# Loading the gate columns of `w_in` from another queue, and doing the gate steps later

## The chip, the cores and the metric

One Trainium2 chip, the same program on all eight of its cores. The metric is the device time in microseconds of the slowest core; the median over runs is given with its lowest and highest. The profile is one execution, recorded on every core; where no core is named, it is the slowest one, core 2.

## The reference, cut to what matters

One layer of a hybrid decoder runs for a prompt of 512 tokens and for 8 samples of 8 new tokens each. `h = RMSNorm(x)` goes through one combined input projection `z = h @ w_in + b_in` with 8208 columns. Among them are the queries, keys and values of the forgetting attention (512 each), eight columns of its forget gate (`a_f`), the queries, keys and values of a matrix memory (512 each), and four columns each of its input and forget gates (`m_i`, `m_f`). The logits of the attention carry a running sum of `log sigmoid(a_f)`, the memory one of `log sigmoid(m_f)`. The sample tokens also attend to 512 past rows per sequence, which a page table finds in `cache_k`, `cache_v` and `cache_logf`:

```python
a_logf = jax.nn.log_sigmoid(af)
cum = jnp.cumsum(a_logf, axis=1)
s = q.k * scale + cum[query] - cum[key]        # causal, then softmax, then times v
```

Behind the three branches (attention, memory, short convolution) come their gated output projections, a convolutional feed-forward block (`w_up`, `w_down`), a gated input embedding and the final norm.

## The kernel before, in words

Each core computes keys, values and gates for all 512 prompt tokens (rotated so that its own 64 come last) and for the 8 tokens of its sample, 520 columns in all, and everything else for its own tokens only. There is no exchange between cores.

The work is a list of **jobs**, one output tile of 128 columns of a weight each; keys and values have two jobs per tile (two halves of 260 tokens). The order is `ak` (8 jobs), `aq` (4), `av` (8), `cc`, `cx`, `cb` (4 each), `gc` (8), `oc` (8), then `mk`, `mq`, `mv`, `mo`, `ga`, `oa`, `gm`, `om`, `wo`, then `ua`/`ub` by turns, `emb`, `down`, `pg`. Every engine walks the same list. Between jobs it runs **steps**, written out by hand with `behind(job, names)` (lines 180 to 255): a step runs on each engine that has a function of that name, right behind its part of that job.

Weights come as **ring blocks** of 1 MB (two tiles, 1024 rows of 1 KB) into a ring of five (`RING`, L623), all from SyncE's queue (SP) and in order. Block n waits until the last job of block n - 5 is done. Block 0 and 1 serve `ak`, 2 and 3 `aq`, 4 and 5 `av`, 6 and 7 `cc`. Small jobs of SP hang behind chosen blocks (`later`).

For precision ScalarE rounds each tile to `w_hi` (L790), three jobs ahead in its program; VectorE, or GpSimd for the first two tiles, takes the remainder `w_lo` or `w_lob` (L1446, L677). TensorE multiplies `w_hi` with `a_hi` and `a_lo` (L1062, L1063) and `w_lo` with `a_hi` (L1066); `aq` and other jobs on own tokens use L1083 and L1088. Results go through four PSUM banks (`SLOTS`), and ScalarE evicts keys and values (L817).

At the start SP loads the 2 MB of `xs` (L562, L564), then `gmix`, then the ring. ScalarE and VectorE normalise, TensorE transposes, and ScalarE evicts eight parts of `a_hi` (L797), rounding tile 0 after the fourth. GpSimd meanwhile issues some twenty small loads on its own queue: the bias and gain rows, and then the sixteen **gate columns** into `ws_in` (L666, L667), each 1024 rows of 32 bytes, and three small biases (`gbias`, L670).

The gate steps follow: `gate_weights` on ScalarE spreads the columns to 96 (`ws`, L880) and rounds them (`ws_hi`, L882); `gate_rest` on GpSimd makes `ws_lo` (L690); both stand behind `ak` job 1. `gates` is 48 matmuls of TensorE (L1148 to L1150) and the copy `gs` (L887) behind job 4, the third `ak` tile; `softplus` (L893 to L895, with two table loads), `forget` (VectorE, L1496 to L1499), `forget_turn` (L1157) and `forget_out` (L899) follow job by job. `turn` 0 behind `cc` 0 waits for `lf_ready` of `forget_out`, and so does `small_rows` on SP. `past` on GpSimd, behind job 3, gathers 4 parts each of `l_past` (L697), `k_c` (L702) and `v_c` (L705), all on its queue, then the two memory states. `ws` and `ws_hi` lie in the memory of `v_t`, so the first value eviction waits for `gates_done`.

## Time and profile before

| | us |
|---|---|
| median of 3 runs (lowest to highest) | 503.19 (501.52 to 505.33) |
| the profiled execution | 496.18 |
| its span (slowest core, core 2) | 494.4 |
| spans of cores 0 to 7 | 492.1, 486.1, 494.4, 485.1, 492.4, 483.9, 493.8, 478.4 |
| TensorE busy | 425.9 (86%) |
| VectorE, ScalarE, GpSimd busy | 231.6, 198.5, 64.9 |
| SP's queue q1 | 87.91 MB, 64.7% of 16 engines |
| GpSimd's queue q0 | 2.95 MB, 3.8% of 16 engines |

A span runs from the first instruction of a core to its last, and the profiled execution lasts 1.8 us more than the longest. PE is TensorE, PEld its weight loads, DVE VectorE, ACT ScalarE, POOL GpSimd. L790 is line 790 of the kernel. A queue's share is the time that its packets took over the time of sixteen engines. In a timeline a row has its start in us, its duration in us, engine, line, operation, what it writes and reads, and in brackets the idle time ahead of it with what ended it.

### The profile page before, as it was taken

To read this page: it belongs to the slowest core of one execution; us is meant where nothing else is said; L and a number is where in the kernel's file an instruction comes from. 1 tells how busy PE (TensorE), PEld (TensorE's weight loads), DVE (VectorE), ACT (ScalarE), POOL (GpSimd) and SP (SyncE) were. 2 spreads that over 40 slices of the span, in tenths; PEclk is the share of its full clock that TensorE was granted. 3 is DMA by queue.
4 is the path that set the end of the run, shared out by engine and by line. 5 is a ranking of instruction groups with operands and counts; after the bars stand their busy time and mean duration, and the time that the engine had idled before them with its cause. 6 is when DMAs were issued, how large, how long until landed. Compare 5 with 4: busy or idle time off the path is not lost.

```text
span 494.4 us, 9203 instructions; the slowest of 8 cores (478.4 to 494.4 us)
## 1 busy us (share of the span) xinstructions
PE 425.9 (86%) x3634; PEld 392.5 (79%) x3634; DVE 231.6 (47%) x566; ACT 198.5 (40%) x423; POOL 64.9 (13%) x97
## 2 busy tenths in 40 slices
PE   2509979999869999999999984799988888899995
PEld 1309969997645849999999883699988788899995
DVE  1405017158853407356363762453778878400044
ACT  4415156278443423345374342516543343211142
POOL 9105730000000000204010000000122212100001
PEclk9999989999858999989999897599999999999999
DMA  8785564676483557742569255799999999999921
GB/s 196 76 138 130 131 184 165 177 166 151 146 260 109 57 141 210 96 50 74 155 176 252 65 138 148 269 276 278 288 282 288 282 291 302 300 274 278 310 92 25
DMA packets 83775, 91.79 MB, mean 186 GB/s; under 512 B 2662, under 2 KB 78691, under 8 KB 83728
## 3 DMA queue, kind: packets, MB, share of 16 engines
q1 hardware_dynamic: 81732, 87.91, 64.7%
q0 software_dynamic: 1712, 2.95, 3.8%
q10 hardware_dynamic: 288, 0.34, 0.6%
q8 instruction: 29, 0.48, 0.4%
q14 instruction: 14, 0.11, 0.1%
HBM read 90.02 MB, written 1.17 MB: 184 GB/s over the span
## 4 chain that ended last, share of the span: by engine, by line
PE 54%; DMA 19%; DVE 11%; ACT 6%; issue 5%; another core or an unknown queue 2%; SPq 1%; ACTq 0%; POOL 0%; DVEq 0%; POOLq 0%
DMA ring<-in_w_in 16%; PE psum L1113 8%; PE psum L1129 8%; PE psum L1062 6%; PE psum L1063 6%; PE psum L1066 6%; PE psum L1083 5%; DVE w_lob L1446 5%; DMA ring<-in_w_up 3%; PE psum L1088 2%; ACT w_hi L790 2%; DVE y_f L1721 1%; PE psum L1239 1%; DVE y_f L1722 1%
## 5 line engine op out<-in xcount | busy, mean ns | idle before, releaser
L790 ACT ACTIVATE w_hi<-ring 128x1024 fp32r<-128x1024 f32 x86 | 90.3, 1053 | 46.5 <-DMA ring<-in_w_in 44.6
L1446 DVE TENSOR_TENSOR w_lob<-ring,w_hi 128x1024 bf16<-128x1024 f32 x70 | 85.2, 1218 | 39.3 <-PE psum L1066 20.8
L1062 PE MATMUL psum<-a_hi,w_hi 128*128 128x260 f32 x256 | 67.9, 298 | 15.5 <-ACT w_hi L790 15.2
L1083 PE MATMUL psum<-h_two,w_hi 128*128 128x208 f32 (+1 forms) x384 | 62.5, 312 | 10.2 <-ACT w_hi L790 10.2
L1063 PE MATMUL psum<-a_lo,w_hi 128*128 128x260 f32 x256 | 66.6, 294 | 0.9 <-issue 0.9
L1083 PEld LDWEIGHTS psum<-h_two,w_hi 128*128 128x128 f32 x384 | 54.8, 219 | 15.6 <-issue 15.4
L1062 PEld LDWEIGHTS psum<-a_hi,w_hi 128*128 128x128 f32 x256 | 51.1, 200 | 17.1 <-ACT w_hi L790 15.6
L1113 PE MATMUL psum<-a_own,ring 128*128 128x112 f32 x480 | 56.3, 276 | 0.0
L1113 PEld LDWEIGHTS psum<-a_own,ring 128*128 128x128 f32 x480 | 54.8, 192 | 0.0
L1063 PEld LDWEIGHTS psum<-a_lo,w_hi 128*128 128x128 f32 x256 | 51.3, 200 | 0.4 <-issue 0.4
L1129 PE MATMUL psum<-hid,ring 128*128 128x112 f32 (+1 forms) x352 | 39.8, 275 | 0.0
L1129 PEld LDWEIGHTS psum<-hid,ring 128*128 128x128 f32 x352 | 39.6, 192 | 0.1
L1066 PE MATMUL psum<-a_hi,w_lo 128*128 128x260 f32 x256 | 37.4, 287 | 2.6 <-issue 2.6
L1066 PEld LDWEIGHTS psum<-a_hi,w_lo 128*128 128x128 f32 x256 | 33.9, 193 | 3.0 <-issue 3.0
L757 POOL TENSOR_TENSOR yr_f<-y_f,rstd 128x74 f32<-128x74 f32 x22 | 17.3, 787 | 139.0 <-DVE y_f L1723 139.0
L850 ACT ACTIVATE rest<-psum,cols 128x76 f32<-128x76 f32 (+1 forms) x48 | 15.3, 319 | 30.8 <-PE psum L1088 30.6
L1088 PE MATMUL psum<-h_b,w_lob 128*128 128x78 bf16 x384 | 24.6, 211 | 3.4 <-DVE w_lob L1446 3.3
L1446 DVE TENSOR_TENSOR w_lo<-ring,w_hi 128x1024 fp32r<-128x1024 f32 x14 | 17.2, 1226 | 21.9 <-PE psum L1066 21.9
L827 ACT ACTIVATE s_f<-y_f 128x74 f32<-128x74 f32 x22 | 5.8, 266 | 46.5 <-DVE y_f L1723 46.5
L1083 PE MATMUL psum<-a_two,w_hi 128*128 128x208 f32 (+1 forms) x176 | 24.1, 280 | 0.0
L868 ACT ACTIVATE a_own<-x_t,cols 128x76 f32<-128x76 f32 (+1 forms) x16 | 5.6, 353 | 45.9 <-DVE x_t L1709 32.4
L1709 DVE TENSOR_TENSOR x_t<-psum,x_t 128x74 f32<-128x74 f32 x8 | 1.9, 234 | 42.5 <-PE psum L1129 42.5
(370 smaller groups left out, 621.4 us busy)
## 6 DMA issues: line engine op xcount, KB each, us to landing
ring<-in_w_in SPq DMA_DIRECT2D x32, 1024.0 KB, 19.8
ring<-in_w_up SPq DMA_DIRECT2D x22, 1024.0 KB, 11.5
ring<-in_w_down SPq DMA_DIRECT2D x8, 1024.0 KB, 9.1
ring<-in_w_o SPq DMA_DIRECT2D x4, 1024.0 KB, 13.4
ring<-in_w_ple_gate SPq DMA_DIRECT2D x4, 1024.0 KB, 6.8
ring<-in_w_down SPq DMA_DIRECT2D x4, 768.0 KB, 6.7
xs<-in_xp SPq DMA_DIRECT2D x4, 512.0 KB, 10.2
ring<-in_w_oc SPq DMA_DIRECT2D x2, 1024.0 KB, 8.2
```

The source lines that it names most:

```text
L757: pool.tensor_tensor(yr_f[:, i % 4, :], y_f[:, i % 4, :], rstd[:, 2:NB], ALU.mult).then_inc(yr_ready, 1)
L790: act.activation(w_hi[:, t % HI_BUFS], source_tile(t), ACT.Copy).then_inc(hi_ready, 1)
L827: act.activation(s_f[:, i % 4, :], y_f[:, i % 4, :], ACT.Tanh, scale=0.5).then_inc(fsig_done, 1)
L850: act.activation(rest[:, slot, 0:w], half, ACT.Identity, bias=col(BIAS[kind] + i), scale=scale_of(kind)).then_inc(rest_ready, 1)
L1062: pe.matmul(dst, w_hi[:, t % HI_BUFS, k, :], a_hi[:, k, cols_], start=(k == 0), stop=False)
L1063: pe.matmul(dst, w_hi[:, t % HI_BUFS, k, :], a_lo[:, k, cols_], start=False, stop=False)
L1066: last = pe.matmul(dst, w_lo[:, t % 2, k, :], a_hi[:, k, cols_], start=False, stop=(k == depth - 1))
L1083: pe.matmul(bank[:, 0:n], w_hi[:, t % HI_BUFS, k, :], two[:, 2 * k * wide:2 * k * wide + n], start=(k == 0), stop=False)
L1088: last = pe.matmul(bank[:, 0:wide], w_lob[:, t % LO_ROOMS, k, :], one[:, k, :], start=False, stop=(k == depth - 1))
L1113: last = pe.matmul(bank[:, 0:w], weight(job, k), moving[:, k * n:k * n + w], start=(k == 0), stop=(k == depth - 1))
L1129: last = pe.matmul(psum[:, (job + j) % SLOTS, 0:w], ring_tile(m, kt, tiles)[:, k - k0, j * P:(j + 1) * P], hidden[:, k * NC:k * NC + w], s ...
L1446: dve.tensor_tensor(low_part(t), source_tile(t), w_hi[:, t % HI_BUFS].bitcast(F32), ALU.subtract).then_inc(lo_dve, 1)
```

## The change

The two loads of the gate columns go to SP's queue and are issued behind ring blocks 0 and 1, ahead of block 2. The three biases stay on GpSimd's queue and get a semaphore of their own. `gate_weights` and `gate_rest` move behind `aq` 1, the gate product behind the third value job, and each of the steps after it by as much, up to `forget_out` behind the seventh. The gather of `cache_v` becomes a step of its own on GpSimd, behind the fifth value job, and waits for `gates_done`, because `ws` and `ws_hi` now lie in the memory of `v_c`; the value eviction no longer waits for the gates. The loads of the memory states stay in `past`.

```diff
@@ -184,11 +184,12 @@
 behind(at("ak", 0, 0), ("constants",))
 behind(at("ak", 0, 1), ("own_columns",))
 behind(at("ak", 1, 1), ("past_rows",), ("past",))
-behind(at("ak", 2, 0), ("gates",))
-behind(at("ak", 2, 1), ("softplus",))
-behind(at("ak", 3, 0), ("forget",))
-behind(at("ak", 3, 1), ("forget_turn",))
-behind(at("aq", 0), ("forget_out",))
+behind(at("aq", 1), ("gate_weights",))
+behind(at("av", 1, 0), ("gates",))
+behind(at("av", 1, 1), ("softplus",))
+behind(at("av", 2, 0), ("forget",), ("past_values",))
+behind(at("av", 2, 1), ("forget_turn",))
+behind(at("av", 3, 0), ("forget_out",))
 behind(at("aq", 3), ("own_queries",))
 FOX0 = at("cc", 0)
 behind(FOX0 + 5, ("past_turn",), ("past_sums",))
@@ -355,8 +356,8 @@
         v_t = keep("v_t", [P, WT, T])
         v_tok = keep("v_tok", [P, QB, CW])
         v_c = keep("v_c", [P, PAGES, CW])
-        ws = over("v_t", 0, "ws", [P, KD, 96])
-        ws_hi = over("v_t", 3072, "ws_hi", [P, KD, 96], F32R)
+        ws = over("v_c", 0, "ws", [P, KD, 96])
+        ws_hi = over("v_c", 3072, "ws_hi", [P, KD, 96], F32R)
         ws_lo = over("v_tok", 0, "ws_lo", [P, KD, 96], F32R)
         smp = over("v_tok", 7168, "smp", [P, KD, NEW])
         ws_in = over("v_tok", 3072, "ws_in", [P, KD, AH + 2 * MH])
@@ -454,8 +455,8 @@
 
 
         x_in = [sem(f"x_in{b}") for b in range(5)]
-        cst_in, ident_in, gmix_in, rows_in, gate_w_in, keep_in, xown_in, prow_in, page_in, past_logf_in, past_k_in, past_v_in = (
-            sem(n) for n in ("cst_in", "ident_in", "gmix_in", "rows_in", "gate_w_in", "keep_in", "xown_in", "prow_in", "page_in", "past_logf_in", "past_k_in", "past_v_in"))
+        cst_in, ident_in, gmix_in, rows_in, gate_w_in, gate_b_in, keep_in, xown_in, prow_in, page_in, past_logf_in, past_k_in, past_v_in = (
+            sem(n) for n in ("cst_in", "ident_in", "gmix_in", "rows_in", "gate_w_in", "gate_b_in", "keep_in", "xown_in", "prow_in", "page_in", "past_logf_in", "past_k_in", "past_v_in"))
         mem_in, n0_in, outs, kv_out = sem("mem_in"), sem("n0_in"), sem("outs"), sem("kv_out")
         w_landed = [sem(f"w_landed{i}") for i in range(RING)]
         psum_free = [sem(f"psum_free{i}") for i in range(SLOTS)]
@@ -609,7 +610,12 @@
                 sp.wait_ge(n_new_ready, 1)
                 sp.dma_start(d["n_s"], n0[:]).then_inc(outs, 16)
 
-            later = {5: [masks]}
+            def gate_columns():
+
+                sp.dma_start(ws_in[:, :, 0:AH], w_in[:, :, COL_AF:COL_AF + AH]).then_inc(gate_w_in, 16)
+                sp.dma_start(ws_in[:, :, AH:AH + 2 * MH], w_in[:, :, COL_MI:COL_MI + 2 * MH]).then_inc(gate_w_in, 16)
+
+            later = {1: [gate_columns], 5: [masks]}
             for job, step in ((at("av", 3), small_rows), (FOX0 + 8, kv_rows), (at("oc", 1), conv_rows), (at("wo", 0), memory_out)):
                 later.setdefault(JOBS[job][3][0] + RING, []).append(step)
             for n in range(len(BLOCKS)):
@@ -663,11 +669,9 @@
             pool.dma_start(rows3[0:2 * FT, :], d["ffn_st"].rearrange("j (t p) -> (j t) p", p=P)).then_inc(rows_in, 16)
             pool.memset(ws[:], 0.0).then_inc(zeroed, 1)
             pool.dma_start(pages[:], d["page_table"].unsqueeze(0).broadcast_to([P, PAGES])).then_inc(page_in, 16)
-            pool.dma_start(ws_in[:, :, 0:AH], w_in[:, :, COL_AF:COL_AF + AH]).then_inc(gate_w_in, 16)
-            pool.dma_start(ws_in[:, :, AH:AH + 2 * MH], w_in[:, :, COL_MI:COL_MI + 2 * MH]).then_inc(gate_w_in, 16)
             pool.wait_ge(zeroed, 2)
             for r0, c0, n in ((0, COL_AF, AH), (32, COL_MI, MH), (64, COL_MF, MH)):
-                pool.dma_start(gbias[r0:r0 + n, :], brows[c0:c0 + n].rearrange("(p o) -> p o", o=1)).then_inc(gate_w_in, 16)
+                pool.dma_start(gbias[r0:r0 + n, :], brows[c0:c0 + n].rearrange("(p o) -> p o", o=1)).then_inc(gate_b_in, 16)
 
             def remainder(t):
 
@@ -701,11 +705,15 @@
                 for j in range(PAGES):
                     pool.indirect_dma_start(k_c[:, j, :], None, d["cache_k"].rearrange("a s l h e -> (a s) (l h e)"),
                                             bass.IndirectOffsetOnAxis(idx[:, j:j + 1], 0)).then_inc(past_k_in, 16)
+                pool.dma_start(m0[:], d["m_st"]).then_inc(mem_in, 16)
+                pool.dma_start(c_st[:], d["C_st"].rearrange("h v k -> v h k")).then_inc(mem_in, 16)
+
+            def past_values():
+
+                pool.wait_ge(gates_done, 1)
                 for j in range(PAGES):
                     pool.indirect_dma_start(v_c[:, j, :], None, d["cache_v"].rearrange("a s l h e -> (a s) (l h e)"),
                                             bass.IndirectOffsetOnAxis(idx[:, j:j + 1], 0)).then_inc(past_v_in, 16)
-                pool.dma_start(m0[:], d["m_st"]).then_inc(mem_in, 16)
-                pool.dma_start(c_st[:], d["C_st"].rearrange("h v k -> v h k")).then_inc(mem_in, 16)
 
             def late_inputs():
 
@@ -743,7 +751,7 @@
                 for j in range(2):
                     pool.tensor_copy(u_f[:, :, OWN + 2 + j], cols[:, FST + j * FT:FST + (j + 1) * FT]).then_inc(state_ready, 1)
 
-            mine = {"past": past, "mem_sums": mem_sums, "mem_out": states, "mem_rows": late_inputs, "own_columns": gate_rest}
+            mine = {"past": past, "mem_sums": mem_sums, "mem_out": states, "mem_rows": late_inputs, "gate_weights": gate_rest, "past_values": past_values}
             for job in range(NJ):
                 kind, i, _, _ = JOBS[job]
                 for t in LO_AT.get(job, ()):
@@ -807,8 +815,6 @@
                     act.wait_ge(cols_ready, 2)
                     act.wait_ge(gemm_done, job + 1)
                     dst = {"ak": k_t, "av": v_t, "mk": mk_t, "mv": mv_t}[kind]
-                    if kind == "av":
-                        act.wait_ge(gates_done, 1)
                     if kind == "mk":
 
                         act.wait_ge(scores_done, 5)
@@ -874,7 +880,8 @@
 
             def gate_weights():
 
-                act.wait_ge(gate_w_in, 80)
+                act.wait_ge(gate_w_in, 32)
+                act.wait_ge(gate_b_in, 48)
                 act.wait_ge(zeroed, 2)
                 for n, (r0, c0, cn) in enumerate(((0, 0, AH), (32, AH, MH), (64, AH + MH, MH))):
                     act.activation(ws[:, :, r0:r0 + cn], ws_in[:, :, c0:c0 + cn], ACT.Copy).then_inc(ws_spread, 1)
@@ -1006,7 +1013,7 @@
                 act.wait_ge(flast_done, g + 1)
                 act.activation(f_out[:, 4 * g * P:(4 * g + n) * P], psum[0:12, 6 + g % 2, 0:n * P], ACT.Copy).then_inc(flast_out, 1)
 
-            mine = {"own_columns": gate_weights, "gates": gates, "softplus": softplus, "forget_out": forget_out, "turn_out": turned_rows, "exp": exp, "probs_out": probs_out,
+            mine = {"gate_weights": gate_weights, "gates": gates, "softplus": softplus, "forget_out": forget_out, "turn_out": turned_rows, "exp": exp, "probs_out": probs_out,
                     "values_out": values_out, "conv_out": conv_out, "mem_spread_out": mem_spread_out, "mem_exp": mem_exp,
                     "mem_state_out": mem_state_out, "extra_out": extra_out, "turn_mk_out": turn_m, "turn_mv_out": lambda w: turn_m(w + 5),
                     "mem_new_out": mem_new_out, "mem_std": mem_std, "own_out": own_rows_out, "embed_out": embed_out, "ffn_last": ffn_last}
```

## Rows read from the trace of the kernel before

**Rows 1.** The cores: span from first to last instruction, mean granted clock.

```profile
...
core 2: 494.4 us, clock 0.950
core 3: 485.1 us, clock 0.950
...
core 6: 493.8 us, clock 0.926
core 7: 478.4 us, clock 0.951
```

**Rows 2.** Busy time by engine in one late stretch, granted clock, DMA share, GB/s.

```profile
core 2: us, PE busy (x) PEld busy (x) DVE busy (x) ACT busy (x) POOL busy (x), PEclk, DMA share, GB/s
310.00:460.00 150.00, 136.09 (x1286) 133.18 (x1286) 80.89 (x253) 53.04 (x142) 17.32 (x22) 0.96 0.96 284
```

**Rows 3.** Timeline of ScalarE: core 2 (two rows), then cores 6 and 7.

```profile
18.02 2.42 ACT L797 ACTIVATE a_hi<-psum,gmix 128x512 fp32r<-128x512 f32 x4 [1.74 <-PE psum L1037]
35.41 1.06 ACT L790 ACTIVATE w_hi<-ring 128x1024 fp32r<-128x1024 f32 x1 [14.96 <-DMA ring<-in_w_in]
...
24.69 1.06 ACT L790 ACTIVATE w_hi<-ring 128x1024 fp32r<-128x1024 f32 x1 [7.23 <-DMA ring<-in_w_in]
...
37.34 1.06 ACT L790 ACTIVATE w_hi<-ring 128x1024 fp32r<-128x1024 f32 x1 [16.76 <-DMA ring<-in_w_in]
```

**Rows 4.** DMA queues from 0 to 30 us: core 2, then core 6.

```profile
q0 software_dynamic: 531, 0.20, 33.9%
...
q0 software_dynamic: 608, 0.20, 9.6%
```

**Rows 5.** Busy time by stretch: core 2 (two rows), then core 6.

```profile
14.00:24.00 10.00, 5.33 (x23) 4.11 (x21) 5.11 (x11) 4.63 (x10) 0.00 (x0) 1.00 0.75 50
34.00:54.00 20.00, 17.49 (x120) 17.05 (x120) 7.83 (x21) 9.36 (x16) 11.64 (x12) 1.00 0.54 142
...
14.00:24.00 10.00, 2.12 (x13) 1.38 (x11) 3.76 (x8) 2.42 (x4) 0.58 (x1) 0.71 0.84 124
```

**Rows 6.** Timeline of TensorE on core 2: where jobs and steps begin.

```profile
36.51 0.58 PE L1062 MATMUL psum<-a_hi,w_hi 128*128 128x260 f32 x1 [15.19 <-ACT w_hi L790]
...
42.82 0.38 PE L1062 MATMUL psum<-a_hi,w_hi 128*128 128x260 f32 x1
...
54.48 0.28 PE L1148 MATMUL psum<-a_hi,ws_hi 128*96 128x260 f32 x1
...
74.83 1.09 PE L1083 MATMUL psum<-h_two,w_hi 128*128 128x208 f32 x8
...
80.25 0.36 PE L1062 MATMUL psum<-a_hi,w_hi 128*128 128x260 f32 x1
...
104.44 1.02 PE L1083 MATMUL psum<-h_two,w_hi 128*128 128x208 f32 x8
```

**Rows 7.** The tile `ring` on core 2 from 0 to 24 us.

```profile
DMA to landing us min/median/max: 32.2/36.4/40.5
```

**Rows 8.** The gate steps: core 2's stretches and instructions, then ScalarE on core 4.

```profile
54.40:60.30 5.90, 5.90 (x52) 5.90 (x51) 0.00 (x0) 0.48 (x1) 4.60 (x5) 1.00 0.52 122
60.30:68.00 7.70, 4.64 (x30) 4.01 (x29) 0.00 (x0) 0.74 (x3) 5.25 (x6) 0.90 0.62 176
...
67.26 0.84 ACT L887 ACTIVATE gs<-psum,gbias 96x260 f32<-96x260 f32 x2 [12.03 <-remote]
...
51.84 0.84 ACT L887 ACTIVATE gs<-psum,gbias 96x260 f32<-96x260 f32 x2 [5.18 <-PE psum L1150]
```

**Rows 9.** The tile `v_c` on core 2.

```profile
L1246 PE MATMUL psum<-v_c,pt x8: 592/592/643, 174.4 to 177.5; 128*64 128x512 f32 x8
L705 POOL DMA_INDIRECT v_c<-in_cache_v,idx x4: 952/957/957, 60.5 to 64.3; - x4
```

**Rows 10.** A stretch of core 2, and a row of core 6's timeline of TensorE.

```profile
120.00:140.00 20.00, 14.27 (x109) 10.29 (x107) 16.12 (x41) 8.65 (x15) 0.00 (x0) 0.87 0.49 146
...
84.40 0.59 PE L1066 MATMUL psum<-a_hi,w_lo 128*128 128x260 f32 x1 [5.97 <-issue]
```

## The prediction

> **What bounds the kernel now.** I read the cores first. The spans run from 478.4 to 494.4 us, the cores come in pairs of a slow and a quicker one, and the slowest, core 2, has a clock of 0.950 against 0.951 on the quickest: the clock does not pick the slowest core [rows 1]. Then the late stretch: from 310 to 460 us core 2 moves 284 GB/s with its DMA engines busy 0.96 of the time [rows 2]. That third of the run goes as fast as the ring of weight blocks arrives, so what happens earlier counts only by how soon a core enters it.
>
> The change edits the first 105 us, so I took ScalarE's timeline there. On core 2 ScalarE has evicted four columns of `a_hi` by 18.02 + 2.42 = 20.4 us and then waits 14.96 us for ring block 0; the first rounding starts at 35.41. On core 7 it starts at 37.34, on core 6 at 24.69 [rows 3]. Same program, 12.7 us of spread. The DMA view of the first 30 us says what differs: GpSimd's queue q0, which carries the gate columns, holds 33.9% of sixteen engines on core 2 (10.2 us of every engine for 0.20 MB) and 9.6% (2.9 us) on core 6 [rows 4]. From 14 to 24 us core 2 gets 50 GB/s and core 6 gets 124 [rows 5]. So on the late cores the 32-byte gate rows stand in the way of block 0, and TensorE's first product starts at 36.51 behind it [rows 6].
>
> **The change part by part, on core 2.**
>
> *Start.* Without the gate loads ahead of it, block 0 can be rounded no earlier than 20.4 us (ScalarE's own work) and, by the best core of now, no later than 24.7. I take the middle, 22.4, and add the rounding of 1.06: TensorE starts at 23.5 and not 36.5, so 13.0 us earlier (bounds 10.7 to 15.0). On core 6 the same arithmetic gives 2.3 (0 to 4.3).
>
> *Block 2 behind the gate columns.* SP now issues block 0, block 1, both gate loads, then block 2. TensorE needs block 2 when the eight key jobs are done. Job 0 with the `constants` transposes takes 42.82 - 36.51 = 6.3; the four up to the gates take 54.48 - 42.82, 2.92 each, so seven take 20.4 [rows 6]: 23.5 + 26.7 = 50.2 us. It lands after: block 0 at 22.4; block 1, 1 MB at 284 or at 124 GB/s, 3.7 to 8.5 us; the gate rows at 2.9 to 10.2 us of each engine; block 2 another 3.7 to 8.5; and the `cache_k` gather, which moves forward with `past` (GpSimd no longer does `ws_lo` ahead of it), 1 MB more, 0 to 8.5. That is 33 to 58, middle 45: no wait is taken, 8 us at the upper end. No row shows a 32-byte row on SP's queue; the dearest end is the longest landing of a ring block now, 40.5 us [rows 7], laid on an issue at 27: 67 us, 17 us late.
>
> The Trainium skill's page "DMA: Bandwidth & Descriptors", section "Issuing engines are not separate DMA queues", says that loads started by different engines end on the same sixteen DMA engines and interleave. By it the gate rows cost what they cost before and only their place counts; the sum above treats them so. Were place of no account either, the sum would be zero.
>
> *Gate steps moved.* The 48 gate matmuls take 5.9 us of TensorE [rows 8] and take them again among the value jobs: zero. On core 2 ScalarE waits for them until 67.26, 7 us after TensorE had issued them at 60.3, and TensorE is busy 4.64 of 7.70 us there; on core 4 ScalarE goes on at 51.84 after 5.18 us [rows 8]. The trace does not say why, so I let the lag move along: 0, bounds 7 us gained (it goes) and 0. The three copies and `ws_hi` on ScalarE and `ws_lo` on GpSimd now stand behind `aq` 1; a value job of 2.92 us needs ScalarE for an eviction and at most one rounding of 1.06, and four PSUM slots cover what is put between. `softplus` with its two table loads leaves the place ahead of the query roundings for the same cover: I count nothing. Its successors stay early: `forget_out` is now behind the seventh value job, and `turn` 0, two jobs later, is what waits for it. `small_rows` on SP waits for it too, behind ring block 10, and block 10 itself needs the eighth value job done, so SP is held, and blocks 11 and on with it, only if ScalarE falls more than a job behind TensorE. The eviction of values no longer waits for the gates: nothing, as no such wait shows.
>
> *Past values.* Four gathers, 0.96 us each on GpSimd, 1 MB, leave the stretch where blocks 4 and 5 come in and wait for `gates_done`; behind that wait GpSimd's program has only `late_inputs`, after `mk` 0. ScalarE's wait for the gate columns has the roundings for `aq` 3 behind it, and the columns stand ahead of block 2, which those jobs need anyway. First use is 174.4 us [rows 9], over 90 us of cover; without it the gather's own 7 to 10 us would show there.
>
> *Value jobs.* They can start at 50.2 + 5.4 (80.25 - 74.83, [rows 6]) = 55.6. Block 4 needs 2 MB more than block 2 at 142 GB/s, the rate of 34 to 54 us [rows 5]: 45 + 14 = 59, a new wait of 4 us (0 to 12). So at the first `cc` job, now 104.44 us, core 2 is 13.0 - 4 = 9 us earlier. Core 6 has 2.3, less 0 to 2, plus what the absent value gather gives: now it loses 6.0 us inside a value product while its DMA is slow [rows 10]. I take 3.
>
> *What is left at the end.* From 120 to 140 us core 2 keeps TensorE busy 14.27 of 20 us [rows 10]: ring-bound, and there a lead shrinks. Cores 2 and 3 end at 979.5 us together, cores 6 and 7 at 972.2 [rows 1], though within each pair they lie 9.3 and 15.4 apart, so partners may share what one of them wins. I keep six tenths, a choice between 0 and 1: 5.4 on core 2, 2 on its partner. If the pair shares evenly core 2 gets 3.7, if not 5.4; as it is the one with the wait, I take **5.2 us**. The profiled execution took 496.2 (span 494.4 and 1.8 around it), so 491.0. The median of the runs is 503.2, 7.0 above the profiled one; I subtract from the median: **498.0 us**.
>
> **Rivals.**
>
> *Given back (within 1%).* Core 6 rounds block 0 10.7 us before core 2 and ends 0.6 us before it; core 7, which starts late at 37.3, ends first [rows 1, 3]. If leads survive at 0.6 / 10.7, 13 us become 0.7: 502.5. For it: those spans, and the ring-bound stretch. Against it: core 2's DMA itself idled at 50 GB/s then, so the change gives back transfer time, not only a lead of TensorE.
>
> *Slower.* The gate rows in SP's queue stop the ring: its blocks used to share the engines with them and now stand in line. It decides from block 2 landing after 63 us on core 2 (50.2 + 13.0) or 52 on core 6. At 67 us core 2 loses 17 - 13 = 4 and core 6 some 15; the pair's mean is 9.5, half kept is 5: 508. For it: 10.2 us of engine time for 64 KB, and that GpSimd's queue can no longer run beside the ring. Against it: 26.7 us of products stand ahead, and core 6 pays only 2.9. The Trainium skill's page "DMA: Bandwidth & Descriptors" (section "SWDGE vs HWDGE vs iDMA") has the engine going round between the queues at packet ends; by that, one queue gives this line-up.
>
> *Does nothing.* Block 0 is late for another reason, such as the bias rows of the same queue, which stay. Then the first rounding stays at 35 to 40 us and the time at 503.
>
> **Chances.** About 1%, 5 us, is what can be told from no change here. Forecast (own range 489 to 500) 0.50, of which 0.45 lies over 5 us below the median and 0.05 within 5; given back 0.23; does nothing 0.07; slower 0.20. So faster 0.45, within 1% 0.35, slower 0.20. The lower end 489 takes the full 15 us start and the vanished 7 us lag at six tenths; the upper end 507 stops just short of the slow rival, and with what lies below 489 leaves two in ten outside.
>
> **What would show it.** Right if the first rounding starts at 20.4 to 24.7 us on all cores, the gate loads land between blocks 1 and 2, TensorE reaches `aq` 0 without a long wait, and the first `cc` job on core 2 is near 95 us. Given back if `cc` starts early and DMA waits of ScalarE at 100 to 290 us grow by as much. Slower if TensorE or ScalarE waits on the ring before `aq` 0 or `av` 0 for over 10 us. The sum is wrong if block 0 still lands after 30 us anywhere.

## The result

The changed kernel takes 513.3 us (median of 4 runs, 506.0 to 522.6) against 502.4 for the kernel before (4 runs, 497.9 to 505.3). The ratio is 1.022, 95% interval 1.014 to 1.031. It is slower, clear of no change though not of 2%, and 513.3 lies above the range forecast (489 to 507). A second set on another chip gave 1.019 (1.011 to 1.027). Some executions of any kernel run in a slower state, at a lower clock on one die or both: ratios compare the fast ones alone ("none" where they are too few; e4_before_none had no fast one, so its ratio is weak), medians take all, and the core means of the table below leave out those in which a die's clock is under 0.88.

The page of the changed kernel, whose slowest core is core 0: its span, the packets, SyncE's own queue q1, the chain that ended last (shares of the span), and ScalarE's roundings (busy, mean ns | idle before, releaser).

```profile
span 511.9 us, 9203 instructions; the slowest of 8 cores (487.2 to 511.9 us)
...
DMA packets 85791, 91.79 MB, mean 179 GB/s; under 512 B 4710, under 2 KB 80739, under 8 KB 85744
...
q1 hardware_dynamic: 83812, 87.98, 63.7%
...
PE 51%; DMA 27%; SPq 7%; DVE 6%; ACT 5%; issue 4%; POOL 0%; ACTq 0%; POOLq 0%; DVEq 0%
...
L798 ACT ACTIVATE w_hi<-ring 128x1024 fp32r<-128x1024 f32 x86 | 90.2, 1053 | 72.3 <-DMA ring<-in_w_in 65.7
```

The same of the kernel before (core 2):

```profile
DMA packets 83775, 91.79 MB, mean 186 GB/s; under 512 B 2662, under 2 KB 78691, under 8 KB 83728
...
PE 54%; DMA 19%; DVE 11%; ACT 6%; issue 5%; another core or an unknown queue 2%; SPq 1%; ACTq 0%; POOL 0%; DVEq 0%; POOLq 0%
...
L790 ACT ACTIVATE w_hi<-ring 128x1024 fp32r<-128x1024 f32 x86 | 90.3, 1053 | 46.5 <-DMA ring<-in_w_in 44.6
```

SPq, SyncE issuing loads, stands in the chain with 7%, where it had 1% before; DMA has 27%, before 19%. ScalarE idles 65.7 us for ring blocks ahead of its roundings, before 44.6. The packets under 512 B have grown by 2,048, the rows of the gate columns: in SyncE's queue each row is a packet of 32 B. In the trace of the kernel before GpSimd's queue carried the same bytes as 32 packets of 2 KB.

The timeline of SyncE on core 2 (start, length) says where it begins:

```profile
5.91 3.21 SPq L629 DMA_DIRECT2D ring<-in_w_in  x2
9.16 8.96 SPq L615 DMA_DIRECT2D ws_in<-in_w_in  x1
18.16 10.10 SPq L616 DMA_DIRECT2D ws_in<-in_w_in  x1
28.30 35.94 SPq L629 DMA_DIRECT2D ring<-in_w_in  x4
```

Two loads of 32 KB each hold SyncE for 9.0 and 10.1 us, and block 2 is issued at 28.30. Before it was issued at 10.5 on this core. What that does is in the timeline of ScalarE, the same core: the first roundings of blocks 0, 2, 3 and 4. Block 2 landed at 56.17, just ahead of its rounding.

```profile
27.43 1.06 ACT L798 ACTIVATE w_hi<-ring 128x1024 fp32r<-128x1024 f32 x1 [6.67 <-DMA ring<-in_w_in]
56.20 1.06 ACT L798 ACTIVATE w_hi<-ring 128x1024 fp32r<-128x1024 f32 x1 [5.00 <-PE psum L1073]
67.50 1.06 ACT L798 ACTIVATE w_hi<-ring 128x1024 fp32r<-128x1024 f32 x1 [8.56 <-DMA ring<-in_w_in]
81.86 1.06 ACT L798 ACTIVATE w_hi<-ring 128x1024 fp32r<-128x1024 f32 x1 [11.78 <-DMA ring<-in_w_in]
```

The first rounding comes at 27.43 and not at 35.41 [rows 3]: 8.0 us won. TensorE then loses more than that (a wait of TensorE for a rounding can be a wait for its block):

```profile
57.35 1.09 PE L1090 MATMUL psum<-h_two,w_hi 128*128 128x208 f32 x8 [1.16 <-issue]
68.70 1.96 PE L1090 MATMUL psum<-h_two,w_hi 128*128 128x208 f32 x8 [8.35 <-ACT w_hi L798]
83.06 0.56 PE L1069 MATMUL psum<-a_hi,w_hi 128*128 128x260 f32 x1 [9.53 <-ACT w_hi L798]
```

1.2 us at the first query job, 8.4 at the third (block 3) and 9.5 at the first value job (block 4). The chain of waits of that core, up to that job, has 44.58 us from the issue of block 4 at 37.26 to its use, the time in line behind blocks 2 and 3 included:

```profile
28.30 6.23 SPq L629
...
37.26 44.58 DMA ring<-in_w_in
81.86 1.06 ACT w_hi L798
```

Means over the eight cores of the profiled executions, before and after: first rounding 30.4 and 26.2 us (24.7 to 39.6 before, 24.0 to 29.0 after), first tile of block 2 rounded at 59.0 and 54.7, block 3 at 66.9 and 65.5, block 4 at 70.8 and 77.7, block 6 (`cc`) at 91.1 and 103.7, block 8 (`cx`) at 101.1 and 112.0, end 488.3 and 501.9. TensorE starts the first `cc` job at 99.3 and 110.2. So 4 us ahead turns into 7 behind by block 4, and at `cc` it is 11. (Up to block 5 the kernel before has done the gate product already and the changed one has not, so these figures understate how late the changed kernel is there.)

Core 2 shows how the loss begins, not how it ends: it comes to its first `cc` job 10.0 us later than before (114.41 after 104.44) and yet ends at 487.2 us, where it ended at 494.4.

### The profile page after: what moved, and what is told of

The parts are those of the page before. It is cut to its first block, busy times and chain, and to the rows that moved or that the text cites. A ratio compares the mean times of both kernels' runs of the same rounds, so it can differ in the third digit from the quotient of the medians.

```text
span 511.9 us, 9203 instructions; the slowest of 8 cores (487.2 to 511.9 us)
## 1 busy us (share of the span) xinstructions
PE 430.6 (84%) x3634; PEld 398.8 (78%) x3634; DVE 232.4 (45%) x566; ACT 198.7 (39%) x423; POOL 62.8 (12%) x95
## 4 chain that ended last, share of the span: by engine, by line
PE 51%; DMA 27%; SPq 7%; DVE 6%; ACT 5%; issue 4%; POOL 0%; ACTq 0%; POOLq 0%; DVEq 0%
DMA ring<-in_w_in 18%; PE psum L1120 10%; DMA ring<-in_w_up 8%; PE psum L1136 8%; PE psum L1069 5%; PE psum L1070 5%; PE psum L1073 5%; PE psum L1090 4%; DVE w_lob L1453 2%; SPq L629 2%; SPq L616 2%; PE psum L1095 2%; SPq L615 2%; ACT w_hi L798 2%; PE psum L1246 1%
## 5 line engine op out<-in xcount | busy, mean ns | idle before, releaser
L798 ACT ACTIVATE w_hi<-ring 128x1024 fp32r<-128x1024 f32 x86 | 90.2, 1053 | 72.3 <-DMA ring<-in_w_in 65.7
L1453 DVE TENSOR_TENSOR w_lob<-ring,w_hi 128x1024 bf16<-128x1024 f32 x70 | 85.2, 1218 | 43.4 <-ACT w_hi L798 27.2
L1069 PE MATMUL psum<-a_hi,w_hi 128*128 128x260 f32 x256 | 68.5, 300 | 17.5 <-ACT w_hi L798 17.5
L1090 PE MATMUL psum<-h_two,w_hi 128*128 128x208 f32 (+1 forms) x384 | 62.5, 312 | 23.3 <-ACT w_hi L798 23.3
L1120 PE MATMUL psum<-a_own,ring 128*128 128x112 f32 x480 | 57.7, 280 | 0.0
L1120 PEld LDWEIGHTS psum<-a_own,ring 128*128 128x128 f32 x480 | 56.2, 196 | 0.0
L765 POOL TENSOR_TENSOR yr_f<-y_f,rstd 128x74 f32<-128x74 f32 x22 | 17.3, 788 | 150.0 <-DVE y_f L1730 150.0
L1073 PEld LDWEIGHTS psum<-a_hi,w_lo 128*128 128x128 f32 x256 | 34.4, 196 | 1.4 <-issue 1.4
L1453 DVE TENSOR_TENSOR w_lo<-ring,w_hi 128x1024 fp32r<-128x1024 f32 x14 | 17.5, 1252 | 28.2 <-PE psum L1073 28.1
L1095 PE MATMUL psum<-h_b,w_lob 128*128 128x78 bf16 x384 | 25.1, 214 | 4.0 <-DVE w_lob L1453 4.0
L1090 PE MATMUL psum<-a_two,w_hi 128*128 128x208 f32 (+1 forms) x176 | 25.2, 287 | 2.2 <-ACT w_hi L798 2.2
L856 ACT ACTIVATE rest<-psum,cols 128x76 f32<-128x76 f32 (+1 forms) x48 | 15.3, 318 | 25.5 <-PE psum L1095 25.4
L1090 PEld LDWEIGHTS psum<-a_two,w_hi 128*128 128x128 f32 x176 | 22.4, 199 | 2.5 <-issue 2.5
## 6 DMA issues: line engine op xcount, KB each, us to landing
ring<-in_w_up SPq DMA_DIRECT2D x22, 1024.0 KB, 12.8
ring<-in_w_o SPq DMA_DIRECT2D x4, 1024.0 KB, 12.8
```

The lines of the kernel that those rows point to most:

```text
L765: pool.tensor_tensor(yr_f[:, i % 4, :], y_f[:, i % 4, :], rstd[:, 2:NB], ALU.mult).then_inc(yr_ready, 1)
L798: act.activation(w_hi[:, t % HI_BUFS], source_tile(t), ACT.Copy).then_inc(hi_ready, 1)
L856: act.activation(rest[:, slot, 0:w], half, ACT.Identity, bias=col(BIAS[kind] + i), scale=scale_of(kind)).then_inc(rest_ready, 1)
L1069: pe.matmul(dst, w_hi[:, t % HI_BUFS, k, :], a_hi[:, k, cols_], start=(k == 0), stop=False)
L1073: last = pe.matmul(dst, w_lo[:, t % 2, k, :], a_hi[:, k, cols_], start=False, stop=(k == depth - 1))
L1090: pe.matmul(bank[:, 0:n], w_hi[:, t % HI_BUFS, k, :], two[:, 2 * k * wide:2 * k * wide + n], start=(k == 0), stop=False)
```

## The experiments

"Slowest core" is a rough measure here: a kernel's runs lie up to 20 us apart, and the slowest core is some 13 to 19 us above the mean of the eight. So the table has, beside the time, the mean of the eight spans over all timed runs less that of the kernel before on the same chip (its standard error 1 to 3 us). The other columns are means over the cores of the profiled execution, in us: when blocks 2, 3 and 4 were issued, the first rounding of all (r0), the first of block 4 (r4) and of block 8, the first `cx` tile (r8). The chips have the kernel before at 498.1 to 504.1 us, so a time is to be read against the one in brackets.

| kernel | issued 2, 3, 4 | r0 | r4 | r8 | median us (before) | ratio, 95% | core mean |
|---|---|---|---|---|---|---|---|
| before | 8.9, 22.7, 31.9 | 30.4 | 70.8 | 101.1 | | | |
| changed | 27.2, 32.6, 34.4 | 26.2 | 77.7 | 112.0 | 513.3 (502.4) | 1.022, 1.014 to 1.031 | |
| h3_again | 26.4, 32.0, 33.3 | 24.8 | 76.9 | 111.1 | 516.1 (504.1) | 1.019, 1.011 to 1.027 | +10.5 |
| e1_pool | 8.7, 22.3, 32.4 | 30.3 | 62.4 | 96.1 | 497.6 (498.1) | 1.001, 0.997 to 1.006 | -1.5 |
| e2_pool_late | 9.6, 17.1, 25.3 | 23.6 | 65.7 | 100.4 | 505.9 (498.1) | 1.015, 1.005 to 1.026 | +3.6 |
| e3_after_none | 10.2, 17.3, 25.8 | 23.9 | 62.5 | 96.8 | 493.9 (498.1) | none | -5.4 |
| e4_before_none | 9.2, 16.9, 25.5 | 23.5 | 64.5 | 94.5 | 504.2 (498.1) | 1.020, 1.013 to 1.027 | -1.0 |
| f1_before_sp | 26.3, 31.0, 32.9 | 25.0 | 81.4 | 109.3 | 507.1 (504.1) | 1.010, 1.002 to 1.017 | +6.2 |
| f2_wide | 17.3, 19.6, 28.1 | 24.4 | 66.1 | 100.8 | 505.9 (504.1) | 1.003, 0.995 to 1.011 | -1.1 |
| f3_one | 24.5, 28.8, 35.9 | 27.6 | 73.3 | 107.5 | 508.0 (504.1) | 1.006, 0.999 to 1.013 | +4.7 |
| f4_late | 8.9, 17.6, 26.0 | 23.9 | 62.6 | 105.0 | 513.5 (504.1) | none | +6.6 |
| g4_hold | 25.0, 25.6, 26.8 | 23.9 | 76.6 | 110.6 | 511.6 (500.0) | 1.033, 1.021 to 1.045 | +5.4 |
| g2_act_head | 12.8, 22.5, 28.9 | 27.4 | 63.0 | 96.8 | 499.8 (500.0) | 1.007, 1.001 to 1.014 | -2.4 |
| g3_act_late | 9.4, 17.6, 26.2 | 24.3 | 66.6 | 100.7 | 501.2 (500.0) | 1.011, 1.001 to 1.021 | -1.6 |
| g1_pool_past | 9.2, 17.1, 25.4 | 23.5 | 69.3 | 104.9 | 506.6 (500.0) | 1.016, 0.994 to 1.037 | +1.4 |
| h1_hold3 | 9.8, 25.1, 26.1 | 24.0 | 61.8 | 97.1 | 501.1 (504.1) | 0.997, 0.990 to 1.004 | -5.4 |
| h2_behind3 | 9.1, 17.5, 42.8 | 24.6 | 75.1 | 109.3 | 511.8 (504.1) | 1.029, 1.016 to 1.042 | +5.6 |
| h4_before_act | 12.3, 22.7, 29.1 | 27.2 | 66.9 | 98.8 | 507.0 (504.1) | none | -3.9 |

My first theory (Q): two loads of 1,024 short rows each keep SyncE from issuing ring blocks, and the ring comes late. Its rivals: the new places of the steps (S), and a price that the short rows have wherever they are issued.

### Which half of the change: e1_pool, f1_before_sp

```diff
 e1_pool, against the changed kernel:
-            later = {1: [gate_columns], 5: [masks]}
+            later = {5: [masks]}
+            pool.dma_start(ws_in[:, :, 0:AH], ...)              # behind `pages`
+            pool.dma_start(ws_in[:, :, AH:AH + 2 * MH], ...)
 f1_before_sp, against the kernel before: the reverse
```

> The changed kernel with the two gate-column loads given back to GpSimd's queue, at their old place; all step moves, the memory places and the later cache_v gather stay. Theory Q (the 2048 rows of 32 bytes in SP's queue hold the ring back): block 2 is issued near 10 us again and the time falls from 513 to 500 to 505 us. Rival S (the moved gate steps and gathers cost the time): it stays at 510 to 515, with the first value rounding still near 78 us.

> The kernel before with one half of the change only: the two loads of the gate columns stand in SyncE's queue behind ring block 1; every step keeps its old place. Theory Q (the two loads take SyncE's queue for some 19 us, and ring blocks 2 to 6 come late by it): block 2 issued at about 27 us, the first rounding of block 4 at 75 to 80 us instead of 62 to 66, cores' end 10 to 15 us later, time 505 to 513, ratio 1.015 to 1.03. Besides, the gate step at the second key job now waits for the columns (they landed at 44 to 50 us in the changed kernel), so it may be slower than the changed kernel. Rival P (the steps' new places are part of the loss, the loads in SyncE's queue alone cost little): 496 to 501, ratio within 0.995 to 1.005.

With the loads back on GpSimd's queue and every step in its new place, the time is that of the kernel before, 1.001: the moved steps, the later value gather and the moved `ws` memory cost nothing, S falls, and the loss needs the loads in SyncE's queue. The other half alone has block 2 at 26.3 and block 4 rounded at 81.4, as Q says, later even than in the changed kernel. But it loses less, 1.010 and +6.2 on the core mean. TensorE starts the first `cc` job at 107.5 us there (mean of the cores), in the changed kernel at 110.2; with the loads on GpSimd's queue the new order is ahead, 94.3 (e1_pool) after 99.3. The gate product fits this: in f1_before_sp it is done at 49.2, before the long wait at block 4, in the changed kernel it starts at 89.7, behind that wait. So the steps' move is free only while the ring is on time.

### Without the loads: e3_after_none, e4_before_none, and the loads later on GpSimd's queue: e2_pool_late, g1_pool_past

```diff
 e3_after_none (the changed kernel) and e4_before_none (the kernel before):
-    both loads of ws_in
+            pool.memset(ws_in[:], 0.0)
 e2_pool_late, against e1_pool: the two loads behind `remainder(0)`
 g1_pool_past: behind the gathers of `k_c`; ("gate_weights",) behind at("av", 0, 1)
```

> The changed kernel without the gate-column loads: ws_in is set to zero by GpSimd, so the gates are those of the biases alone. Theory Q and rival R: the first value rounding comes near 58 to 64 us and the time is 490 to 498. Rival S: 505 or more, as the steps are all still where the change put them.

> The kernel before without the gate-column loads: ws_in is set to zero by GpSimd. It prices the loads where they were. If they are what delays block 0 (Q and R alike): first rounding at 20 to 25 us on all cores and 494 to 500 us. If block 0 was late for another reason: no change, 502.

> The changed kernel with the gate-column loads on GpSimd's queue, issued only behind GpSimd's first remainder, so after block 0 has landed. Theory Q: the first rounding starts at 20 to 25 us on all cores, SP issues block 2 near 10 us, and the time is 494 to 501. Rival R (the rows are equally dear on any queue, because they slow every DMA of the core while they last): blocks 2 to 4 land late all the same, the first value rounding is near 75 us and the time 505 to 512.

> The changed kernel with the two loads on GpSimd's queue behind the gathers of the past keys (some 55 us), and the rounding of the gate columns behind the second value job. Start and blocks 2 to 5 as without the loads: first rounding 24 us, block 4 at 62.5 us. GpSimd's queue moved such rows at the start in some 10 us; here they come beside the masks and block 5. If rows cost the ring little when another queue carries them: time 492 to 498, as without the loads (493.9). If it goes as with the loads behind the first remainder (505.9): 502 to 508.

Without the loads the first rounding starts at 22.7 to 25.0 us on all cores: the forecast's window for the start (20.4 to 24.7) was what is there once the rows are gone altogether. In the changed kernel it is 2.3 us later, as the rows already run beside block 1. But e4 misses what every theory expected, 494 to 500. Its cores end 1.0 us earlier on the mean and its slowest core no earlier: in the profiled execution they ended between 454.6 and 500.5. Its five times go from 492.7 to 513.1, and its ratio of 1.020 settles little. Its slowest core is 18.4 us above the mean, before on that chip 13.9. In e3 it is 13.2, in h1_hold3 17.6 and in h4_before_act 19.5. So a start that is right on all cores shortens the mean core by up to 5.4 us, and the slowest core, which is the metric, gets part of it or none. I did not find what sets that spread, but the record says what goes with it: over the cores and runs of each kernel a longer span goes with a lower granted clock (correlation -0.74 to -0.94), though not for each core (core 2 of the kernel before ended last, at 0.950). In e4's profiled execution core 4 (454.6 us, clock 0.968) had TensorE at the lower of its two levels (1.2 GHz) for 29 us and busy for 413.6, core 7 (500.5 us, 0.919) for 81 us and busy for 432.3; the other 27 us between them are idle time of TensorE. Which brings the other about is not shown.

The two late places on GpSimd's queue keep blocks 2 to 4 on time and still lose: r4 is 3.2 and 6.8 us later than in e3, and the rows then share the engines with blocks 3 to 5, the masks and the past keys. So a place off SyncE's queue is not free by itself. e2's time is in rival R's range, its r4 of 65.7 is not; g1's interval holds both answers.

### Rows, bytes, one load or two: f2_wide, f3_one

```diff
 f2_wide:
-    sp.dma_start(ws_in[:, :, 0:AH], w_in[:, :, COL_AF:...]); sp.dma_start(ws_in[:, :, AH:...], ...)
+    sp.dma_start(ws_in[:].rearrange("p k c -> p (k c)"), w_in[:, 0, 0:KD * (AH + 2 * MH)])
 f3_one: the first load on GpSimd's queue behind `pages`, the second still behind block 1
```

> The changed kernel, in which the two loads (2,048 rows of 32 B, 64 KB in all) are one load of the same 64 KB in 128 rows of 512 B, at the same place in SyncE's queue; it leaves the right gate columns out, so the gates are computed from other numbers. If rows are what is paid for: the issue takes under 2 us instead of 19, block 2 is issued at about 9 to 11 us, first rounding 24 us, block 4 rounded at 62 to 66 us, time 490 to 498. If it is the bytes or merely the place in the queue: issue near 19 us again, block 2 at 27, time 505 to 513.

> The changed kernel with one of the two loads (1,024 rows of 32 B) back on GpSimd's queue at its old place, the other still in SyncE's queue behind block 1. Theory Q with a price by the row: SyncE is held about 9.5 us instead of 19, block 2 issued at 17 to 19 us, block 4 rounded at 68 to 73 us (between 62.4 with both on GpSimd's queue and 77.7 with both on SyncE's), time 500 to 505. If the harm comes only when both are there (a threshold: room in the ring of loads), 496 to 499.

The same 64 KB in 128 rows: SyncE's timeline on core 2 in f2_wide.

```profile
4.94 5.52 SPq L628 DMA_DIRECT2D ring<-in_w_in  x2
10.51 6.64 SPq L615 DMA_DIRECT2D ws_in<-in_w_in  x1
17.19 34.93 SPq L628 DMA_DIRECT2D ring<-in_w_in  x4
```

The load waits 6.6 us and not the under 2 expected, but it waits in block 2's stead. Without it block 2 is issued at 10.2 and block 3 at 17.3; here block 2 at 17.3 and block 3 at 19.6. So it puts block 2 back by 7.1 us and block 3 by 2.3; 2,048 rows put them back by 17.0 (27.2 - 10.2) and 15.3 (32.6 - 17.3). The price goes with the rows and not with the bytes, and the ratio goes back to 1.003 (the 505.9 us are above the 490 to 498 expected, on a chip that has the kernel before at 504.1). One load of the two on SyncE gives a part of the harm, so a threshold is not seen: r4 73.3, core mean +4.7. But its block 2 came at 24.5, not at 17 to 19: the one load held SyncE for 14.3 us on core 2, longer than either of the two in the changed kernel. The other load, on GpSimd's queue, had slowed blocks 0 and 1 besides (first rounding 27.6).

### The hold without the rows: g4_hold, h1_hold3

```diff
 g4_hold (h1_hold3: the same with later = {2: ...}), no loads of ws_in, it is zeroed:
-    sp.dma_start(ws_in...) twice
+    sp.wait_ge(hi_ready, 1)
```

> The changed kernel without the two loads of the gate columns (the gates are computed from their biases alone); in their place SyncE's queue waits for the first rounding, so ring block 2 is issued at about 26 us as in the changed kernel, with no small rows anywhere. If the late issue of block 2 is the whole loss (theory hold): the roundings of blocks 2, 3 and 4 come as in the changed kernel, 55, 66 and 78 us, and the cores end some 12 us later than before, time 508 to 513. If the rows themselves in the queue are a part of it (theory rows: from 25 to 50 us the ring's queue moved only 45 to 84 GB/s there, against 121 to 168 without the rows): blocks 2 to 4 travel at 120 to 170 GB/s from 26 us, block 4 is rounded at 64 to 70 us, time 495 to 503.

> The changed kernel without the two loads (gates from their biases alone), SyncE waiting for the first rounding ahead of ring block 3 instead of block 2. Block 2 is issued at 10 us, block 3 at 25 to 26 instead of 17, block 4 at 26 to 27 (without a hold 25.8). Theory dry queue (the ring's queue has run empty at the hold's end, and the blocks behind it then travel slowly): block 2 lands as without a hold (about 34 us), the slow stretch of 40 to 60 GB/s moves to block 3, block 3 rounded at 56 to 62 us and block 4 at 66 to 72, time 500 to 507. Rival, lead alone: the hold ends before the queue is dry, nothing is slow, block 4 rounded at 62 to 65 us, time 490 to 498.

g4_hold is the clearest run of the study. Nowhere does a short row of the gate columns travel, SyncE merely waits until 25 us, and from block 4 on the ring is as late as in the changed kernel: r4 76.6 (77.7), r8 110.6 (112.0), 511.6 us, ratio 1.033. **The late issue of the ring from block 2 on is enough for the delay; the rows are not needed for it other than as what holds SyncE.** My own second theory, that the rows themselves slow the ring's queue, is not needed. It is not wholly excluded: blocks 2 and 3 were rounded 4.0 and 3.1 us earlier than in the changed kernel (2.7 and 0.3 earlier than in h3_again), and the core mean is +5.4 (standard error 2.6) against +10.5 (1.4).

The slow stretch that had suggested it is there without rows too. Busy time by engine, granted clock, DMA share and GB/s from 34 to 46 us on core 2: the changed kernel, then g4_hold, then e3_after_none.

```profile
34.00:46.00 12.00, 12.00 (x101) 11.92 (x100) 5.14 (x17) 3.81 (x6) 6.31 (x7) 1.00 0.22 45
```

```profile
34.00:46.00 12.00, 12.00 (x102) 12.00 (x101) 2.59 (x3) 2.38 (x4) 7.91 (x9) 1.00 0.26 41
```

```profile
34.00:46.00 12.00, 9.76 (x80) 9.63 (x80) 1.49 (x4) 1.90 (x3) 7.64 (x8) 1.00 0.47 126
```

41 GB/s at a DMA share of 0.26, with three blocks issued (25.0 to 26.8) and waited for. The share is not low everywhere: in g4_hold in that window it is 0.23 to 0.38 on the even cores and 0.65 to 0.71 on the odd ones, at 40 to 51 GB/s on all but core 4 (73). So it is not shown that the engines had nothing to do. As means over the cores the 1 MB of block 2 travels in 20 us in g4_hold and in 8 in e3_after_none, and block 3 starts 14 us later (48 and 34 us).

h1_hold3 holds block 3 until the same 25 us, 8 us past its turn: no slow stretch there (block 2 travels in 8 us, block 3 in 7), r4 61.8, ratio 0.997, nothing lost. Block 2 was about to travel when the hold ended (26 to 35 us), so the queue never ran dry. Its lead was enough, as the rival there had it. The theory of the dry queue is not tried by either run: in g4_hold block 1 still travelled until 28 us, 3 us past the end of the hold.

### Two blocks further back, and behind block 5: h2_behind3, f4_late

```diff
-            later = {1: [gate_columns], 5: [masks]}
+            later = {3: [gate_columns], 5: [masks]}      # h2_behind3
+            later = {5: [masks, gate_columns]}           # f4_late, ("gate_weights",) behind at("av", 0, 1)
```

> The changed kernel with the two loads behind ring block 3 instead of block 1. Theory places (each load of 1,024 rows takes the place of a ring block of 1,024 rows in SyncE's queue): blocks 2 and 3 are issued at 9 and 17 us as without the loads, block 4 at 38 to 44 us, where without the loads the masks would be issued, instead of 25.8; the first three blocks are on time, block 4, needed at about 62 us, lands at 62 to 70 and is rounded at 66 to 72, and the gate columns land at 45 to 55 us, before their rounding. Time 500 to 507. If the loss came only from the lead of block 2: 493 to 499.

> The changed kernel with the two loads behind ring block 5 and the masks instead of behind block 1, and the rounding of the gate columns behind the second value job instead of the second query job. Theory Q: blocks 2 to 5 are issued as in the kernel without the loads, so the block 4 rounding comes at 62 to 66 us; the 19 us now stand ahead of block 6, which is issued at about 70 to 80 us instead of 59 and is first rounded at 96 us: its lead of 37 us takes up most of it, the time 494 to 501. If 19 us of SyncE's queue cost the same wherever they stand: 505 to 513, with the gap ahead of the cc jobs.

SyncE on core 2 in h2_behind3, and ScalarE's first rounding of block 4:

```profile
5.32 22.29 SPq L629 DMA_DIRECT2D ring<-in_w_in  x4
27.65 7.99 SPq L615 DMA_DIRECT2D ws_in<-in_w_in  x1
35.68 7.54 SPq L616 DMA_DIRECT2D ws_in<-in_w_in  x1
43.26 8.69 SPq L629 DMA_DIRECT2D ring<-in_w_in  x2
...
76.80 1.06 ACT L798 ACTIVATE w_hi<-ring 128x1024 fp32r<-128x1024 f32 x1 [22.58 <-DMA ring<-in_w_in]
```

Each load of 1,024 rows took a ring block's place, 8 us, as the theory of places had it: blocks 2 and 3 on time, block 4 at 42.8 where it should have been 25.8, and one wait of 22.6 us in the place of two of 9. The ratio is 1.029. r4 came at 75.1, later than the 66 to 72 expected, since behind the rows the ring again moved slowly (block 4's first half in 12 us), and the time, 511.8, is above the 500 to 507 expected. f4_late misses my 494 to 501: blocks 2 to 5 and r4 (62.6) are as without the loads, and block 6, issued at 64.2 and not at 57.1, is rounded only 2.7 us later (90.7 after 88.0; the 96 of the expectation is block 8's). But the roundings of block 7 are 5.3 us later and those of block 8 are 8.2 (105.0 after 96.8), with waits for the ring of up to 9.3 us at block 8, and the core mean is +6.6, though SyncE was held only 7.5 us on core 2 (2.7 and 4.8; 14.4 on core 5). The lead of block 6 nearly covered it, that of the blocks behind it did not.

### Off both queues: g2_act_head, g3_act_late, h4_before_act; and the changed kernel again: h3_again

```diff
 g2_act_head, against e1_pool: on ScalarE's queue behind its two loads of `cst`
+            act.dma_start(ws_in[:, :, 0:AH], ...); act.dma_start(ws_in[:, :, AH:...], ...)
 g3_act_late: the same behind the last `a_hi`
 h4_before_act: the kernel before, loads as in g2_act_head
```

> The changed kernel with the two loads on ScalarE's own queue, right behind its two loads of constants. Block 2 is issued at about 9 to 10 us. If what costs is that the rows stand in front of ring blocks in one queue: the start stays that of the kernel without the loads, first rounding 24 to 26 us, block 4 rounded at 62 to 66 us, time 490 to 498. If 2,048 small rows slow all loads wherever they are issued: first rounding 30 us or later (as in the kernel before, 30.4) and block 4 at 70 us or later, time 500 to 508. ScalarE is held by the issues (some 8 to 19 us); it has nothing due before the first square, so up to about 10 us of that are free.

> The changed kernel with the two loads on ScalarE's own queue behind the last scaling of the activations (about 28 us). Block 2 at 9 to 10 us, first rounding 24 us. ScalarE then issues for 8 to 19 us, so the second tile's rounding may be 5 to 15 us late. By theory rows the ring's queue moves on at 120 us' worth of its own rate and the loss is ScalarE's own: block 4 rounded at 66 to 72 us, time 496 to 505; by a price for the rows wherever they are, block 4 at 75 us or later, 505 to 513.

> The kernel before with the two loads moved from GpSimd's queue to ScalarE's own, behind its loads of constants; every step keeps its old place. First rounding 26 to 28 us instead of 30.4, block 2 issued at 10 to 13 us, block 4 rounded at 62 to 67 us. If 3 us of start reach the end: 494 to 498, ratio 0.99 to 0.997. If the start's gain is lost further on, as it was in the changed kernel with the loads on this queue (499.8, ratio 1.007): 498 to 504.

> The changed kernel once more, on the chip of the other three: ratio to the kernel before 1.015 to 1.03, block 2 issued at 26 to 28 us, first rounding 24 to 27 us on every core, block 4 rounded at 76 to 80 us.

ScalarE's issues in g2_act_head, core 2:

```profile
1.70 0.62 ACTq L777 DMA_DIRECT2D ws_in<-in_w_in  x1
2.35 1.07 ACTq L778 DMA_DIRECT2D ws_in<-in_w_in  x1
```

The same two loads take 0.6 and 1.1 us to issue (up to 3.5 on other cores) behind two small loads of constants, against 9.0 and 10.1 behind two ring blocks. So most of the length is not the work of issuing; I read it as a wait for room in the queue. The Trainium skill's page "Perfetto Trace Analysis" (section "DMA Optimizations") says that spreading loads over the engines that can issue them may help where the issuing is the limit. This case agrees in part: the loads held ScalarE for 1.7 us and not SyncE for 19.1, and the ratio is 1.007 and not 1.019 to 1.022, but not under 1.

The cores end 2.4 us earlier on the mean, r4 is 63.0. But the rows now travel at the very start, the first rounding is at 27.4, and the time is 499.8, 1.007: no gain. Later on that queue it is 1.011, in the old order of steps 507.0, a miss of my 498 to 504 upwards, though its cores end 3.9 us earlier on the mean. No kernel that loads the gate columns whole was clearly faster than the kernel before. h3_again fell inside all that was expected of it.

## Why the prediction was wrong

**Start: right in kind, too large.** The gate rows on GpSimd's queue did delay block 0, above all on three cores (first rounding at 35.4 to 39.6), and without them there the spread is gone. It was these loads: on core 2 their 32 packets of 2 KB took 4.7 us each, 9.5 of the 10.2 us of every engine, on core 6 1.0 us each. On core 2 the change gave 8.0 us and not 13.0; on core 6 0.5 us was lost (24.69 to 25.23) where 2.3 were forecast. The rows were not gone from the start, only moved to its end, beside block 1 (on core 2 from 23 to 39 us). I also wrote that core 2's DMA had idled at 50 GB/s; it was busy 0.75 of that stretch [rows 5].

**Block 2 behind the gate columns: here it failed.** I priced the gate rows as DMA engine time, 2.9 to 10.2 us, and let the blocks follow each other at 124 to 284 GB/s. That price was of GpSimd's queue and its packets of 2 KB; in SyncE's the 2,048 packets take 1.1 us of each engine. The term that counts, and that the sum did not have, is the time for which SyncE cannot issue: 19.1 us on core 2 (8.96 + 10.10), and behind it 45 GB/s until 46 us. My dearest bound had the issue at 27 us, where it was (27.2), and a landing at 67, but I laid it on block 2 alone and gave the middle of 45 to the sum. Block 2 landed at 56.17 and itself delayed core 2 by only 1.2 us. Block 3, which I did not price, cost 8.4 us. Block 4, for which I had 59 us and a wait of 4, was rounded at 81.86 and cost 9.5. Together 19.0 us of waits where the sum had 4, less the 8.0 of the start, would be 11 us later; the first `cc` job on core 2 starts 10.0 us later, at 114.41. I had written 9 us earlier.

The sentence that I cited from the Trainium skill, page "DMA: Bandwidth & Descriptors", section "Issuing engines are not separate DMA queues", led there: by it only the place of the rows counts in the line of transfers. No run here speaks against the sharing. But the queues differ in who is held behind a load: SyncE for 19.1 us in the changed kernel, ScalarE for 1.7 in g2_act_head, and I had taken the rule to settle that too.

**Steps moved, past values: right at zero** for the time, by e1_pool (its first `cc` job is 5.0 us ahead, its core mean 1.5), with the bound that f1_before_sp adds: behind a late ring the new places are dearer than the old by 2.7 us at the first `cc` job, since the gate product no longer fills a wait.

**What is left at the end: wrong for a loss, open for a gain.** I let 0.6 of a lead reach the end. On the mean of the cores the loss was kept whole: 10.9 us at the first `cc` job and at block 8, 13.6 at the end of the profiled execution, +10.5 on the core mean of the timed runs. By single cores no such factor shows: core 2 was 10.0 us late at `cc` and ended 7.2 us earlier. A lead reached the core mean too (4.3 us at block 8 in e3_after_none, 5.4 in the runs). The median got 4.2 us of it in e3 (493.9 after 498.1) and 3.0 in h1, and nothing in e4 and h4. Whether a free start would have given 498 stays open.

**The rival "Slower"** named the mechanism, SyncE's queue stopping the ring, at 508 and a chance of 0.20. One of its signs came, ScalarE's wait of 11.78 us for the ring before `av` 0. The other, block 2 landing after 63 us on core 2 or after 52 on core 6, came on core 6 alone (55.3; core 2 56.2). Its size was short, as it charged one wait at block 2 and halved it. Of its "for" only the second part held, that GpSimd's queue no longer runs beside the ring; the 10.2 us of engine time were a price of that queue.

**Open**: why three blocks issued together at 25 us move at 41 GB/s for some 12 us (g4_hold), whether the rows have a small share in the loss beside the hold, and what sets the spread between the cores.

## What to carry to other kernels

A load's price in an ordered queue is not its bytes: count its rows against those of the loads behind it, and read how long the issuing engine stands at it. Here 1,024 rows of 32 B took the place of a 1 MB block. Do not carry a load's price from one queue to another: the same 64 KB were 32 packets in one and 2,048 in the other. Ahead of a prefetch stream, price a delay on every block behind it, not only on the next, as the lead is used up by the one that has least. And before work is moved off a place where it was free, ask what wait it would fill if the stream came late.

## What the runs showed of the hardware

- A load of 1,024 rows of 32 B took 7.4 to 11.1 us to issue behind two ring blocks in the changed kernel (all cores; 9.0 and 10.1 on core 2), 2.7 to 9.2 us behind the masks (cores 2 and 5), and 0.6 to 3.5 us on ScalarE's queue at the start (g2_act_head). All 64 KB in one load of 128 rows put block 2 back by 7.1 us and block 3 by 2.3.
- The rows of the two loads were 2,048 packets of 32 B in SyncE's queue. In GpSimd's they were 32 packets of 2 KB, at 1.0 us each on core 6 and 4.7 on core 2.
- In SyncE's queue the packets of 32 B were short, 8 to 9 ns each, about 1.1 us for each of sixteen engines in all, while on core 2 they were spread from 23 to 39 us.
- With SyncE held until 25 us and no short rows, three blocks issued within 2 us moved at 41 GB/s from 34 to 46 us on core 2, while the DMA engines were 26% busy; on core 1 they moved at 51 GB/s with the engines 71% busy.
- Cores that run the same program end far apart, and over all runs a longer span goes with a lower granted clock: 454.6 us at 0.968 and 500.5 us at 0.919 in one execution of e4_before_none.
